# A decoder layer on eight cores: two more slots in SBUF for the early weight pieces, and later places in the load queue for the state input

## The edit

Two slots are added, `STATE_KB` at 136 KB (where `s_t` comes later) and `GATE_KB` at 181.5 KB (where a gate's sigmoid comes later). To make the second one free for longer, `sig_a` and `sig_s` trade places. Both slots come free with `rows_summed`. A piece may use the first one only if its step is before 39, and the second one only if its step is before 64. DVE's first copy into `s_t` waits for the last piece that used the first slot. The first two groups of u's loads stand one and three pieces later in the queue.

Following `own_slots`: pieces 0 to 6 keep their slots. Piece 7 goes to 136 KB and piece 8 to 181.5 KB, both behind `rows_summed`. Piece 9 then waits for piece 3, 10 for 4, and so on up to 18 for 12: a distance of six where it was four. Piece 13 is the last at 136 KB. From there five slots are left: 19 waits for 14, 20 for 15, and so on up to 38 for 33, a distance of five. From piece 39 on each waits for the same piece as before.

```diff
-U_LOAD_AT = (18, 34, M_KEY + 5)
+U_LOAD_AT = (19, 37, M_KEY + 5)
...
-RAW_KB = OWN_RAW_KB + HEAVY_RAW_KB + A_KB + (HEAVY_HI_KB, DIL_KB, KEY_KB)
+STATE_KB, GATE_KB = 136, 181.5
+RAW_KB = OWN_RAW_KB + HEAVY_RAW_KB + A_KB + (HEAVY_HI_KB, DIL_KB, KEY_KB, STATE_KB, GATE_KB)
+USED_UNTIL = {STATE_KB: min(HOP_AT), GATE_KB: AT["p", M["own", C_A[0], 0]]}
...
             free_at.append(piece_at(M_TOKEN - 1))
+        elif kb in USED_UNTIL:
+            free_at.append(SQUARES_AT[3] + 2)
         else:
...
-        slot = min(range(len(RAW_KB)), key=lambda s: free_at[s])
+        slot = min((s for s in range(len(RAW_KB)) if piece_at(m) < USED_UNTIL.get(RAW_KB[s], len(UNITS))),
+                   key=lambda s: free_at[s])
...
-        sig_a = at_kb("sig_a", 177.5, [P, KT, OWN])
-        sig_s = at_kb("sig_s", 181.5, [P, KT, OWN])
+        sig_a = at_kb("sig_a", 181.5, [P, KT, OWN])
+        sig_s = at_kb("sig_s", 177.5, [P, KT, OWN])
...
+                    elif kb in USED_UNTIL:
+                        sp.wait_ge(rows_summed, 1)
...
                 dve.wait_ge(w_made, b + 1)
+                if b == 0:
+                    last = max(m for m in range(PIECES) if RAW_KB[RAW_SLOTS[m][0]] == STATE_KB)
+                    dve.wait_ge(piece_done, own_up_to(last))
```

## The program it belongs to

```python
h = rms_norm(x, norm_mix_pre)
q, k, v, u, gate_a, gate_s = jnp.split(h @ w_in, IN_SPLITS, axis=-1)
# three attention groups (windows 128, 512, 2048; dilations 1, 4, 16), mixed by their log-sum-exp
attn_branch = attn @ w_attn_up
y = gelu(s5_ssm(u, ...))             # diagonal state space, 64 states for each of 64 channel groups
ssm_branch = (y @ w_glu_v) * sigmoid(y @ w_glu_g)
merged = sigmoid(gate_a) * attn_branch + sigmoid(gate_s) * ssm_branch
x = x + rms_norm(merged @ w_out, norm_mix_post)
h = rms_norm(x, norm_ffn_pre)
f = (silu(h @ w_ffn_gate) * (h @ w_ffn_up)) @ w_ffn_down
return x + rms_norm(f, norm_ffn_post)
```

## The kernel as it stood

| | |
|---|---|
| time of the slowest core, median of 3 runs | 871.08 us (868.66 to 871.19) |
| the profiled execution: its own time | 872.61 us |
| its span, core 7 (the slowest; the others 861.8 to 870.4) | 871.1 us |
| TensorE busy on core 7 | 721.3 us (83%) |
| VectorE, ScalarE, GpSimd busy | 191.3, 127.1, 89.7 us |
| bytes moved by DMA | 271.93 MB, mean 312 GB/s |

### One profiled run, no edit

How to read it: one execution, slowest core, us unless ns; L and a number is a source line. 1 busy time by engine, 2 the same in 40 slices (tenths; PEclk the granted TensorE clock), 3 DMA queues, 4 the chain that set the end, 5 groups by cost and what they waited for, 6 DMA issues and landing times.

```text
span 871.1 us, 10670 instructions; the slowest of 8 cores (861.8 to 871.1 us)
## 1 busy us (share of the span) xinstructions
PE 721.3 (83%) x3769; PEld 364.8 (42%) x3769; DVE 191.3 (22%) x522; ACT 127.1 (15%) x214; POOL 89.7 (10%) x104
## 2 busy tenths in 40 slices
PE   5999988998989999999996987677767676667674
PEld 4555444654559647844443432222222222222121
DVE  3452300164764477200114000000000000000001
ACT  5531101211111113211101200000000000000001
POOL 0038403623200020000002000000000000000001
PEclk9888887899998999989997999999999999999998
DMA  7967898689789999999999999999999999999992
GB/s 216 327 237 237 265 208 329 245 289 332 267 322 280 338 340 346 327 341 338 343 338 343 342 343 329 343 344 342 333 339 344 342 333 337 343 347 334 333 341 111
DMA packets 49522, 271.93 MB, mean 312 GB/s; under 512 B 14016, under 2 KB 14528, under 8 KB 17600
## 3 DMA queue, kind: packets, MB, share of 16 engines
q1 hardware_dynamic: 47312, 262.35, 90.2%
q10 hardware_dynamic: 2160, 8.91, 3.0%
HBM read 268.62 MB, written 2.62 MB: 311 GB/s over the span
## 4 chain that ended last, share of the span: by engine, by line
PE 39%; SPq 28%; DMA 23%; DVE 4%; issue 2%; ACT 2%; ACTq 0%; DVEq 0%
SPq L548 25%; PE ps L650 18%; DMA raw<-w 18%; PE ps L603 4%; PE ps L726 3%; DMA raw<-wh 3%; PE ps L641 2%; PE ps L590 2%; PE ps L684 2%; SPq L529 2%; DMA raw<-x_t 2%; DMA u_d<-u_st 1%; PE ps L668 1%; PE ps L646 1%; PE ps L755 1%
## 5 line engine op out<-in xcount | busy, mean ns | idle before, releaser
L650 PE MATMUL ps<-raw,h_st 128*64 128x512 f32 x704 | 168.9, 605 | 68.6 <-DMA raw<-w 62.7
L650 PEld LDWEIGHTS ps<-raw,h_st 128*64 128x64 f32 x704 | 49.9, 137 | 169.7 <-issue 168.5
L650 PE MATMUL ps<-raw,f_st 128*64 128x512 f32 x352 | 85.0, 601 | 41.6 <-DMA raw<-w 41.5
L650 PE MATMUL ps<-raw,h_dil 128*64 128x512 f32 x416 | 112.0, 674 | 8.4 <-DMA raw<-w 8.4
L726 PEld LDWEIGHTS ps<-fold,ev 128*128 128x128 f32 x440 | 54.9, 194 | 43.4 <-issue 42.9
L650 PEld LDWEIGHTS ps<-raw,f_st 128*64 128x64 f32 x352 | 25.1, 136 | 96.1 <-issue 95.9
L726 PE MATMUL ps<-fold,ev 128*128 128x64 f32 x440 | 61.7, 283 | 4.1 <-ACT ev L903 4.1
L1180 DVE TENSOR_TENSOR f_st<-ps,act_t 128x256 f32<-128x256 f32 x11 | 4.7, 425 | 243.5 <-PE ps L726 243.5
L650 PEld LDWEIGHTS ps<-raw,h_dil 128*64 128x64 f32 x416 | 30.1, 150 | 66.0 <-issue 65.4
L603 PE MATMUL ps<-a_both,heavy_high 128*128 128x512 f32 x128 | 43.7, 425 | 0.0
L903 ACT ACTIVATE ev<-ps,rstd 128x512 f32<-128x512 f32 x22 | 15.1, 687 | 188.7 <-PE ps L650 187.3
(11 more groups left out here) (205 smaller groups left out, 716.1 us busy)
## 6 DMA issues: line engine op xcount, KB each, us to landing
raw<-w SPq DMA_DIRECT2D x235, 1024.0 KB, 32.2
raw<-wh ACTq DMA_DIRECT2D x6, 1024.0 KB, 9.5
raw<-x_tok SPq DMA_DIRECT2D x4, 1024.0 KB, 13.8
raw<-x_t SPq DMA_DIRECT2D x3, 1024.0 KB, 13.4
u_d<-u_st ACTq DMA_DIRECT2D x8, 256.0 KB, 6.3
raw<-wh SPq DMA_DIRECT2D x4, 256.0 KB, 7.8
raw<-x_t SPq DMA_DIRECT2D x4, 256.0 KB, 7.3
raw<-wh SPq DMA_DIRECT2D x1, 1024.0 KB, 10.9
```

Source lines behind the costliest of these rows:

```text
L650: mm = nc.tensor.matmul(o[rows, :], own(4 * j + k), w[:, k, :], start=first and k < 2, stop=last and k >= 2)
```

## Measured

New time over old: 0.9906, so faster.

The changed kernel takes 862.05 us in the median of its runs, the kernel before 868.83 in runs beside them (two more than the three of the table ahead, whose median was 871.08). The ratio is 0.9906, with a 95% interval of 0.9885 to 0.9926: faster by 0.9%. The profiled execution has a span of 860.5 us on core 0.

What follows compares the result with a forecast made beforehand. TensorE and its waits for pieces were taken to bound the early stage, the DMA stream the late part. Terms of 5.5 + 3.5 = 9.0 us off the median of 871.1 gave 862 us, range 858 to 868.

Steps and rivals of the forecast that it cites:

- the signs that the prediction named for itself: Among them: wait before piece 19 about 1 us, core 7 at piece 71 about 355 us, rest 507 us.
- first rival: Behind u's loads, which end as now, piece 19 waits 3.5 us; 867 us in all; chance 0.18.
- a lead reaches the end: Early-stage TensorE lead is carried to the end at full value; cores 2 and 7 need 507.2 and 506.9 us.
- The first two waits: Before pieces 17 and 18, core 7: 5.83 us idle plus 2.02 us low clock recoverable; piece 19 then waits 1.0 us.
- the rise belongs to a time and not to a step: Clock goes from 0.81 to 1.00 at about 179 us whatever the step, so 6.85 us won are worth 5.5.
- first term: Waits before pieces 17 and 18: 7.85 less 1.0 is 6.85 us, times the clock 0.81, 5.5 us won.
- the megabyte that is gone from among u's loads: Piece 17 is loaded well before u's loads, so these may end 3.1 us sooner.
- The third wait: Before piece 35: 2.59 us idle and 1.6 us low clock, 4.2 us; 3.5 us taken as won.
- What costs nothing: Wait for rows_summed, DVE's new wait, swap of sig_a and sig_s: cost 0 to 0.5 us, taken as 0.
- The lead not kept: Extra slots are gone by step 64 and the stream limits later on: 870 to 872 us; chance 0.07.
- The clock staying low for longer: 0.81 holds until heavy work ends, about 250 us, not 179: 16 us more, 878 us; chance 0.05.
- The wait moving to piece 19: u's loads, paced by their own issues, end as now, so piece 19 waits 3.5 us; 867 us; chance 0.18.

Runs made afterwards that it cites:

- e2: The changed kernel, unchanged, run again beside the kernel before on the same chip: 0.9884 of the time of the kernel before.
- e9: The changed kernel, unchanged, on a third chip: 0.9913 of the time of the kernel before, 862.94 us.
- e1: The kernel before, unchanged, run again as a control with its own profile: median 866.1 us on this chip.
- e11: The changed kernel with pieces 14 to 18 loaded only in 128 of their 2048 columns (stale weights): 0.9828 of the time of the kernel before.
- e7: The changed kernel without the slot at 136 KB, only the one at 181.5 KB added: 0.9947 of the time of the kernel before.
- e3: The changed kernel's slots alone, u's first two load groups back ahead of pieces 18 and 34: 0.9902 of the time of the kernel before.
- e4: The kernel before with only u's first two load groups moved, ahead of pieces 19 and 37, old four slots: 1.0004 of its time.
- e8: The changed kernel without the slot at 181.5 KB, u's second load group ahead of piece 34: 0.9998 of the time of the kernel before.
- e5: The changed kernel with u's first load group one place later, ahead of piece 20: 0.9882 of the time of the kernel before.
- e10: The changed kernel with u's first load group ahead of piece 20, on a third chip: 0.9876 of the time of the kernel before, 859.79 us.
- e12: The changed kernel with u's first load group issued by ScalarE instead of SyncE: 1.0005 of the time of the kernel before.
- e6: The changed kernel with u's first load group ahead of piece 21: 0.9882 of the time of the kernel before.

## Looking back

### Why the prediction came out as it did

**The time.** Forecast 862 us and 9.0 us won; measured 862.05, and by the ratio 8.2 us won of 868.83 (10 and 7.6 in e2 and e9). The size is right, but it is not the sum of the terms as they were worked out: the state they were worked out in, 0.81 up to 179 us, did not hold in the runs. That two terms changed and the total hardly did is in part luck. Of the signs that the prediction named for itself, several did not come: the wait before piece 19 is 2.4 to 5.6 us and not 1 (at 3.5 it would have given its first rival the word), the piece behind it takes 3.68 us at the lower level of the clock, core 7 reaches piece 71 at 344 and not 355 us, and the rest takes 512 and not 507. The waits before 17, 18 and 35 went as it said, and u's loads end before 132 us.

**What bounds the kernel, and that a lead reaches the end.** Right where it can be seen at like clocks on one chip. e1 to e2: 8.9 us at piece 71, 8.9 us at the end. With more won it is a little less: e9 to e11 it is 9.7 us and 8.1. From the profile before to the first one after it is 15.2 and 11.0 us. One reading of rows 1 was off: the clock stands at 8 up to slice 8, not 12.

**The first two waits.** That pieces 17 and 18 would no longer wait and 19 would be late next, behind u's loads: right. Its size was the step that failed. I took 1.0 us (0.4 to 3.5), and the mean core shows 4.0, 3.5 and 4.1 us. Of the two halves of that estimate one was right: at like clocks u's loads end 3.1 us sooner (125.5 in e1, 122.4 in e2), just the megabyte that I had put there. The other, piece 19 wanted at 130.5 us, rested on the clock of 0.81; in the runs it was wanted 8 to 9 us sooner (landing less wait: 122.8 in the first profile, 121.3 in e2). At 0.81, e7's two cores show 1.4 and 1.0 us, even with one slot less. The step "the rise belongs to a time and not to a step" was only half a finding: it isn't a step's, but it isn't a fixed time of the kernel's either. The factor 0.81 on this term has no place at a clock of 1.00. What made up for it is that the waits of the kernel before grow too (8.4 us in e1). So the first term was 4.9 us of idle time and what the lower level cost behind it; I had 5.5 us, from other parts.

**Why those waits shrink.** The prediction gave the order as the reason: pieces 17 and 18 ahead of u's loads. e3, e4, e7 and e8 show that the order alone gives nothing, and that one slot gives half or none of it. The second half of its argument, the megabyte that is gone from among u's loads, is the part that stands: from the first issue to the last landing they take 17.2 us in e1, 13.6 in e2 and 12.5 in e3. Below that there is little to win by it (e11: 13.7).

**The third wait.** Right in direction and about in size: 3.0 to 0.4 us (e1, e2), forecast 2.6 us of idle time gone with little coming back. What comes back does so at the place named, behind u's second group: before pieces 37 and 38, 0.4 us in e2, 1.1 in the first profile. It is more when more is won ahead of it (e5, e10: 3.0 and 3.2).

**What costs nothing.** The two early megabytes do no harm: u's store is issued at 92.7 us in e2 and at 92.3 in e1, on the mean core. DVE's wait and the swapped tiles leave no row.

**The rivals.** The lead not kept: refuted by e1 and e2; the first profile alone would have spoken for it. The clock staying low for longer: refuted; it was higher. The wait moving to piece 19 is nearest to what the first profile shows (5.64 us on core 0), but mainly through the clock, not because u's loads end as before. That their own issues set a pace of their own, it had in part right (e11). Its price of 867 us did not come, as it left out that the kernel before loses more at that clock as well.

### What to carry to other kernels

A slot is worth more than its own lead where a transfer with a round trip (store, wait, read back) shares the DMA engines with a prefetch stream: the deeper the lead when the trip begins, the fewer bytes lie in the way back (17.2 us of loads in e1, 13.6 in e2; the store's 15.5 and 16.0 us were not shortened). Look for what the stream has in flight at that moment, and not only for what stands ahead of it in the queue. And before a wait is priced to the microsecond, ask at which clock it was seen, and price it at both: here the same wait is 1 or 7 us long.

### What the runs showed of the hardware that I had not expected

The clock of 0.81 comes in stretches of about 160 us that aren't bound to one step of the program. In the profile before it held on all eight cores from 18 to 179 us. In e7 it was cores 2 and 3 from 29 to 188, cores 6 and 7 from 318 to 654 us with a break of 30 us, and cores 0 and 1 from 471 to 629. A pair of cores has it in e8 from 476 us, and in e9 and e12 from 317 and 324 us, twice in a row. Core 0 of e7:

```profile
472.00:625.00 153.00, 132.47 (x514) 46.16 (x512) 2.97 (x7) 11.02 (x19) 0.00 (x0) 0.81 1.00 339
640.00:840.00 200.00, 136.78 (x616) 48.68 (x616) 2.97 (x7) 8.22 (x15) 0.00 (x0) 1.00 1.00 339
```

In e1 to e6 and in the first profile of the changed kernel no core had it. It costs little: late, the stream at 339 GB/s hides it whole. Early, e7's cores 2 and 3 reach piece 71 at 356.9 and 353.0 us, and cores 0, 1, 4 and 5, which have no 0.81 up to there, at 347.6 on the mean, 7 us sooner, where 160 us at 0.81 are 30 us of full clock. Core 2, then core 4, show where much of it is taken back:

```profile
29.00:160.00 131.00, 126.85 (x552) 70.58 (x551) 32.40 (x67) 28.75 (x48) 53.45 (x72) 0.80 0.90 278
...
29.00:160.00 131.00, 116.07 (x607) 65.30 (x606) 35.30 (x69) 30.73 (x50) 57.47 (x75) 0.95 0.91 287
```

The core at 0.81 idles 4.2 us, the other 14.9, and the other's mean clock is 0.95 and not 1.00, since it falls to the lower level behind its waits.

The Trainium skill, "TensorE: Matmul & The Clock Gate", section "Seeing it yourself", has a limiter take a whole die to 13/16 and hold it while the load lasts. The level agrees; here it took two cores of a die at a time as well, and ended with TensorE still fully busy (48.00 of 48.00 us at 1.00 on core 2 of e7). Why it comes when it does, these runs leave open.
